# Turning the next expert's rows in halves of 64 rows behind the bias products

**Profile.** How to read it: one execution, slowest core, us unless ns; L and a number is a source line. 1 busy time by engine, 2 the same in 40 slices (tenths; PEclk the granted TensorE clock), 3 DMA queues, 4 the chain that set the end, 5 groups by cost and what they waited for, 6 DMA issues and landing times. The chain is left out here.

```text
span 1806.9 us, 23517 instructions
## 1 busy us (share of the span) xinstructions
PE 1685.8 (93%) x8030; PEld 1329.4 (74%) x8030; DVE 1370.4 (76%) x1430; ACT 1139.3 (63%) x1156; POOL 214.8 (12%) x236
## 2 busy tenths in 40 slices
PE   5999887889999669999999999999999999999995
PEld 4658654448887558888888888888888888888884
DVE  3269676552344638999999999999999999999993
ACT  3443456552233247777777777777777777777773
POOL 0000000000000220211121111112111111211110
PEclk9999988689999589999999999999999999999998
DMA  7312200012244378999999999999999999999991
GB/s 227 121 36 56 97 1 24 1 46 95 96 135 181 148 236 311 368 379 365 364 376 375 363 369 377 370 367 376 373 373 367 374 377 365 371 373 369 360 375 24
DMA packets 107202, 468.10 MB, mean 259 GB/s; under 512 B 17595, under 2 KB 19835, under 8 KB 74380
## 3 DMA queue, kind: packets, MB, share of 16 engines
q1 hardware_dynamic: 93696, 442.54, 64.7%
q0 software_dynamic: 11344, 24.32, 5.3%
q10 hardware_dynamic: 2108, 0.53, 0.1%
HBM read 459.82 MB, written 23.11 MB: 267 GB/s over the span
## 5 line engine op out<-in xcount | busy, mean ns | idle before, releaser
L1845 DVE TENSOR_TENSOR lo<-raw,hi 128x2048 fp32r<-128x2048 f32 x384 | 868.6, 2293 | 93.2 <-ACT hi L1661 91.2
L1661 ACT ACTIVATE hi<-raw 128x2048 fp32r<-128x2048 f32 x384 | 732.7, 1917 | 153.2 <-PE bank L1448 151.5
L1446 PE MATMUL bank<-hi,xT_hi 128*128 128x512 f32 x1024 | 407.0, 398 | 10.4 <-issue 6.0
L1448 PE MATMUL bank<-hi,xT_lo 128*128 128x512 f32 x1024 | 401.5, 392 | 0.0
L1447 PE MATMUL bank<-lo,xT_hi 128*128 128x512 f32 x1024 | 400.9, 392 | 0.0
L1446 PEld LDWEIGHTS bank<-hi,xT_hi 128*128 128x128 f32 x1024 | 194.0, 189 | 49.6 <-issue 6.4
L1448 PEld LDWEIGHTS bank<-hi,xT_lo 128*128 128x128 f32 x1024 | 193.6, 189 | 41.3
L1447 PEld LDWEIGHTS bank<-lo,xT_hi 128*128 128x128 f32 x1024 | 194.0, 189 | 38.6
L1446 PE MATMUL bank<-hi,aT_hi 128*128 128x512 f32 x512 | 203.9, 398 | 2.6 <-DVE aT_lo L1850 2.6
L1448 PE MATMUL bank<-hi,aT_lo 128*128 128x512 f32 x512 | 200.0, 391 | 0.0
L1447 PE MATMUL bank<-lo,aT_hi 128*128 128x512 f32 x512 | 199.8, 390 | 0.0
(11 more groups left out here) (281 smaller groups left out, 2015.2 us busy)
## 6 DMA issues: line engine op xcount, KB each, us to landing
raw<-w_gate_up SPq DMA_DIRECT2D x256, 1024.0 KB, 7.5
raw<-w_down SPq DMA_DIRECT2D x128, 1024.0 KB, 7.2
w_raw<-w_in SPq DMA_DIRECT2D x16, 1024.0 KB, 5.1
hankel<-vec_dram POOLq DMA_DIRECT2D x4, 1024.0 KB, 6.3
w_raw<-w_out SPq DMA_DIRECT2D x4, 1024.0 KB, 5.0
x_in<-x SPq DMA_DIRECT2D x4, 512.0 KB, 6.9
x<-x SPq DMA_DIRECT2D x1, 2048.0 KB, 7.6
w_raw<-w_branch_a SPq DMA_DIRECT2D x2, 1024.0 KB, 5.8
```

The source lines that it names most:

```text
L1446: te.matmul(out, a[0], b[0], start=first, stop=False)
L1448: return te.matmul(out, a[1], b[0], start=False, stop=last)
L1661: ac.activation(hi[k][:], raw[slot(s, p, m, RAW)][:], ACT.Copy).then_inc(unit_hi, 1)
L1845: ve.tensor_tensor(lo[k][:], raw[slot(s, p, m, RAW)][:], hi[k][:].bitcast(F32), ALU.subtract).then_inc(unit_lo, 1)
```

**Timings so far.**

- time, median of 3: 1812.99 us (1810.74 to 1815.02)
- the profiled execution's own time: 1809.07 us
- its span: 1806.9 us
- mean granted TensorE clock: 0.959
- TensorE (PE) busy: 1685.8 us, 93%
- VectorE (DVE) busy: 1370.4 us, 76%
- ScalarE (ACT) busy: 1139.3 us, 63%
- GpSimd (POOL) busy: 214.8 us, 12%

**Computes.**

```
def run_block(args):
    tok, g, e = args
    xb = x_pad[tok]                              # rows x 1024
    hu = xb @ w_gate_up[e] + b_gate_up[e]        # 1024 -> 2048
    y = clamped_swiglu(hu) @ w_down[e] + b_down[e]
    return y * g[:, None].astype(y.dtype)
```

**Modification.** The rows of expert s+1 are turned directly behind the bias products of step s. They are turned in halves: rows 0 to 63 into bank 6, rows 64 to 127 into bank 7, each half with eight transposes on 64 rows of the array, the halves taking turns. Each bank then holds 64 tokens of all eight column blocks, so ScalarE and VectorE write with another access pattern. They split these rows behind unit 11 instead of ahead of unit 8. The activations are turned as before. The first two experts' rows are turned in halves too. So are the rows in `more_rows_out` of the branch for experts with over 128 rows.

```diff
+    def turned(dst, b, tokens_apart):
+
+        if tokens_apart:
+            return dst[:, :, b * HD:(b + 1) * HD], bank[:, 6 + b, :].rearrange("p (c q) -> p c q", c=DC)
+        return dst[:, 4 * b:4 * b + 4, :], bank[:, 6 + b, :].rearrange("p (c q) -> p c q", c=4)
...
+        def transpose_half(dst, src, c, half):
+
+            r = slice(half * HD, half * HD + HD)
+            return te.matmul(dst, src[r, c * P:(c + 1) * P], ident[r, r], is_transpose=True, start=True, stop=True)
+
+        def x_out(src, event):
+
+            for c in range(8):
+                for b in range(2):
+                    m = transpose_half(bank[:, 6 + b, c * HD:(c + 1) * HD], src, c, b)
+                    if c == 7:
+                        m.then_inc(event, 1)
+
         def x_transpose(e_round, p, event, first=False):
             te.wait_ge(gathered[p], e_round)
-            rows_out(event, xg[p], first)
+            if not first:
+                te.wait_ge(rowsT_lo, event)
+            te.nop(nofuse=True)
+            x_out(xg[p], rowsT_made)
...
                 if m == ACT_TURN and act_turn is not None:
                     act_turn()
-                if m == X_TURN and x_turn is not None:
-                    x_turn()
                 k = slot(s, p, m, SPLIT)
...
             te.wait_ge(late_cols, 3 * (s + 1))
             add_bias(pick[p]).then_inc(hu_made, 1)
+            if x_turn is not None:
+                x_turn()
...
-        def rows_hi(event, dst):
+        def rows_hi(event, dst, of_x):
             for b in range(2):
                 ac.wait_ge(rowsT_made, event + b + 1)
-                ac.activation(dst[:, 4 * b:4 * b + 4, :], bank[:, 6 + b, :].rearrange("p (c q) -> p c q", c=4), ACT.Copy)\
-                    .then_inc(rowsT_hi, 1)
+                ac.activation(*turned(dst, b, of_x), ACT.Copy).then_inc(rowsT_hi, 1)
 
...
                 if m == ACT_ROWS_AT:
-                    rows_hi(4 * s, aT_hi)
-                if m == X_ROWS_AT and not last:
-                    rows_hi(4 * s + 2, xT_hi[1 - p])
+                    rows_hi(4 * s, aT_hi, False)
                 split(s, p, m)
+            if not last:
+                rows_hi(4 * s + 2, xT_hi[1 - p], True)
             sigmoid(s)
...
-        def rows_lo(event, dst, dst_hi):
+        def rows_lo(event, dst, dst_hi, of_x):
             for b in range(2):
                 ve.wait_ge(rowsT_hi, event + b + 1)
-                ve.tensor_tensor(dst[:, 4 * b:4 * b + 4, :], bank[:, 6 + b, :].rearrange("p (c q) -> p c q", c=4),
-                                 dst_hi[:, 4 * b:4 * b + 4, :].bitcast(F32), ALU.subtract).then_inc(rowsT_lo, 1)
+                low, both = turned(dst, b, of_x)
+                ve.tensor_tensor(low, both, turned(dst_hi, b, of_x)[0].bitcast(F32), ALU.subtract).then_inc(rowsT_lo, 1)
...
                 if m == ACT_ROWS_AT:
-                    rows_lo(4 * s, aT_lo, aT_hi)
-                if m == X_ROWS_AT and not last:
-                    rows_lo(4 * s + 2, xT_lo[1 - p], xT_hi[1 - p])
+                    rows_lo(4 * s, aT_lo, aT_hi, False)
                 split(s, p, m)
-            swiglu(s, p, between=11)
+            split(s, p, 11)
+            if not last:
+                rows_lo(4 * s + 2, xT_lo[1 - p], xT_hi[1 - p], True)
+            swiglu(s, p)
 
```

More of the change, by code:

```diff
@@ L1225, in moe @@
     AHEAD = 2
-    ACT_TURN, X_TURN = 2, 5
-    ACT_ROWS_AT, X_ROWS_AT = ACT_TURN + 3, X_TURN + 3
+    ACT_TURN = 2
+    ACT_ROWS_AT = ACT_TURN + 3
     def first_unit(s):
@@ L1597, in more_rows_out @@
         def more_rows_out(n, src, first):
[L1599 to L1602, removed]
+            if first:
+                te.nop(nofuse=True)
+                x_out(src, more_rowsT)
+            else:
+                for b in range(2):
+                    for c in range(4):
+                        i = transpose(bank[:, 6 + b, c * P:(c + 1) * P], src[:, (4 * b + c) * P:(4 * b + c + 1) * P])
+                    i.then_inc(more_rowsT, 1)
             te.wait_ge(more_rows_lo, 4 * n + (2 if first else 4))
@@ L1692, in scalar @@
             split(0, 0, m)
-        rows_hi(0, xT_hi[0])
-        rows_hi(2, xT_hi[1])
+        rows_hi(0, xT_hi[0], True)
+        rows_hi(2, xT_hi[1], True)
         for m in range(4, GU):
@@ L1732, in scalar @@
         y_rows(NE - 2, 0)
-        rows_hi(4 * NE - 2, aT_hi)
+        rows_hi(4 * NE - 2, aT_hi, False)
         split(NE, 0, 3)
@@ L1740, in rows @@
                     ac.wait_ge(more_rowsT, 4 * n + (0 if first else 2) + b + 1)
-                    ac.activation(dst[:, 4 * b:4 * b + 4, :], bank[:, 6 + b, :].rearrange("p (c q) -> p c q", c=4), ACT.Copy)\
-                        .then_inc(more_rows_hi, 1)
+                    ac.activation(*turned(dst, b, first), ACT.Copy).then_inc(more_rows_hi, 1)
             def splits(first, last):
@@ L1868, in vector @@
             split(0, 0, m)
-        rows_lo(0, xT_lo[0], xT_hi[0])
-        rows_lo(2, xT_lo[1], xT_hi[1])
+        rows_lo(0, xT_lo[0], xT_hi[0], True)
+        rows_lo(2, xT_lo[1], xT_hi[1], True)
         for m in range(4, GU):
@@ L1894, in vector @@
             split(NE, 0, m)
-        rows_lo(4 * NE - 2, aT_lo, aT_hi)
+        rows_lo(4 * NE - 2, aT_lo, aT_hi, False)
         split(NE, 0, 3)
@@ L1901, in rows @@
                     ve.wait_ge(more_rows_hi, 4 * n + (0 if first else 2) + b + 1)
-                    ve.tensor_tensor(dst[:, 4 * b:4 * b + 4, :], bank[:, 6 + b, :].rearrange("p (c q) -> p c q", c=4),
-                                     dst_hi[:, 4 * b:4 * b + 4, :].bitcast(F32), ALU.subtract).then_inc(more_rows_lo, 1)
+                    low, both = turned(dst, b, first)
+                    ve.tensor_tensor(low, both, turned(dst_hi, b, first)[0].bitcast(F32), ALU.subtract).then_inc(more_rows_lo, 1)
             def splits(first, last):
```

**Outcome.** Change in run time: -0.72%.

| | before | after |
|---|---|---|
| median | 1812.64 us (1809.29 to 1815.02, 5 runs) | 1797.84 us (1795.64 to 1802.74, 5 runs) |
| ratio to before | | 0.9928, 95% interval 0.9906 to 0.9949 |
| span of the profiled execution | 1806.9 us | 1795.7 us |
| mean granted TensorE clock | 0.959 | 0.957 |
| TensorE busy | 1685.8 us | 1674.9 us |

The account below looks back on a forecast made before the run. TensorE was taken to bound the expert stage. Replacing a 0.885 us turn by 0.7 us saves 0.185 us a step, 5.6 us in 30; about 0.3 us for each of two first-expert turns leaves 5: 1808 us, range 1798 to 1825.

Parts of the forecast that it names:

- TensorE sets the pace, and no other engine takes the gain back: Expert stage: TensorE busy all 36.00 us of a window; the next expert's first low part, ending near 1244.7, just fits before 1245.43.
- The change of form is already paid at the bias: Behind the bias products: the array already changes form there, with products stopping at 1233.43 and the bias load starting at 1233.74.
- The two halves work side by side: At the bias: four loads end within 0.30 us and four products within 0.73 us, so both row halves work at once.
- the size of the half turn: Behind the bias: eight pairs of half transposes at 0.085 us, 0.7 us in all, against 0.885 for the old turn.
- the first expert's two turns: In the stream: these two turns change array form there, at about 0.3 us each, leaving 5 us of the 5.6 saved.
- The case for a slower kernel: Behind the bias: halves run one after the other, sixteen taking 1.36 us; 1828 us; slower by over 0.2% had chance 0.25.

**Why the prediction was right in direction and too small in size.**

The prediction said 1808 us, a gain of 5 us, in a range of 1798 to 1825. Measured were 1797.84 us against 1812.64 for the kernel before, a ratio of 0.9928 (0.9906 to 0.9949): some 13 us, at the very edge of the range. The direction came from the right mechanism, but the size did not.

**The main cause.** In the expert stage every step's time is the sum of what TensorE does; it was busy for all of a window of 36 us. What a block of work costs is told here as the time that it adds to TensorE's stream of 512-column products. Before the change, the turn of the next expert's rows cost 0.885 us and the four bias products, which use 64 rows of the array each, 0.855 us. After it, both together cost 1.355 us. The 0.385 us saved, in 30 steps, are 11.6 us; between the first and the last turn of the activations the stage became 12.1 us shorter. The saving needs two things at once. The half transposes must alternate between the two row halves of the array, and they must stand where the array already has the 64-row form.

- *Full transposes at the new place* took 1809.45 us against 1811.45 for the kernel before (ratio 0.9986): the place and the later splitting of the rows by ScalarE and VectorE alone gave 0.055 us a step.
- *Alternating half transposes at the old place* took 1811.03 us (ratio 0.9999): the change of form and back cost 0.345 us of the 0.385 that the halves save.
- *Half transposes at the new place, all of one half first*, took 1808.86 us (ratio 0.9982): the turn cost 0.80 us instead of 0.50.

**TensorE sets the pace, and no other engine takes the gain back: held.** From 900 to 1760 us of the changed kernel TensorE waited for no engine and no transfer, while ScalarE waited for TensorE 200 times. The prediction had VectorE finish the low part of the next expert's first weight unit some 0.7 us ahead of its use; it had 1.4 us to spare, partly because the turn itself delays that use.

**The change of form is already paid at the bias: held.** The load of the first half transpose stands right behind the last bias load, with no idle time ahead of it. With the halves in mid-stream there were 0.35 us of idle time ahead of the first load. The Trainium skill, in "TensorEngine Tiling (Array Packing)", section "Key Properties", says that changing the tiling mode empties TensorE, and changing only the tile doesn't. The trace agrees: 0.345 us for the way in and back, and no idle time between bias and halves.

**The two halves work side by side: held.** The prediction read it from the four bias loads that end within 0.30 us. In the changed kernel eight half transposes start within 0.19 us, where all on one half only four do: a pair every 0.06 us instead of one. With one half after the other the halves still overlapped in the middle, so the turn cost 0.80 us instead of 0.50 and not twice as much. The Trainium skill, in "TensorE: Matmul & The Clock Gate", section "Part 3: Packing small matmuls — row/col tiling", says that a weight load overlaps running matmuls only where its row group is another one. The two orders agree with it in direction, but this trace doesn't bear out the "only": in the stream on all 128 rows a load starts at 1193.66 us while the product that started at 1193.55 is recorded as running for 0.50 us. Loads and streaming were not timed apart, so which of the two sets the 0.06 us is open. Alternating the halves also alternates the two banks that are written, and no run separates these.

**The step that was off: the size of the half turn.** The prediction put a pair of halves at 0.085 us and the turn at 0.7 us. It had split the 0.11 us of a full transpose evenly into load and streaming, and halved only the streaming. No row showed that split. The trace gives 0.0625 us for a pair and 0.50 us for the turn, so the turn saved 0.385 us a step and not 0.185.

**A second term was off: the first expert's two turns.** They were to cost 0.6 us more, each with its own change of form in the stream. The one in mid-stream cost 0.855 us against 0.885 before: the cheaper halves paid for the change of form. With both terms as measured, the prediction's own sum would have been 11.6 us.

**The case for a slower kernel was off by the same mistake.** There sixteen transposes one after the other were to take 1.36 us, at 0.085 each, and the kernel 1828 us. With all eight of one half first, 0.80 us and 1808.86 us were measured. No run had the halves wholly one after the other. At the 0.062 us between two on one half, sixteen would take 1.0 us and the kernel some 3 us more than before; that is an estimate from the trace.

**What the trace doesn't settle.** The medians differ by 14.8 us and the ratio gives 13.1 us, while the steps give 11.6 us and the spans of the two profiled executions differ by 11.2 us. The interval of the ratio, 9 to 17 us, holds them all; no further cause was looked for.

**What to carry to other kernels.**

Where a small block of work uses half the array's rows, look for other small blocks that can take the same form and put them directly beside it: going in and out of the form cost 0.345 us here, nearly all of the 0.385 that the halves saved. In that form, let neighbouring instructions alternate between the two halves; with the place given, that took a block of sixteen transposes from 0.80 to 0.50 us. Any one of the steps without the others moved the time by 0.2% or less, so testing them singly would have dropped them all.

**What the runs showed of the hardware.**

- A half transpose handles half the data of a full one, with the same 128 columns of weights to load. With all neighbours on one half, one started every 0.062 us, against 0.109 for full ones. The prediction had 0.085 us.
- Alternating between the halves doubled the rate: a pair also took 0.062 us. The average of the other order, 0.80 us for sixteen or 0.050 us each, hides this. There the first transpose of the second half starts 0.18 us before the last one of the first half.
- The weight loads of gate-up landed 9.0 us after their issue in the changed kernel, 7.5 us before (medians of 256 loads), although in a window of 36 us the rate hardly moved, from 374 to 377 GB/s. This goes with the place of turn and splitting, and hardly with the speed: it was 8.5 to 8.7 us in the three other kernels with the turn behind the bias, and 7.6 us with the halves in mid-stream. From 900 to 1760 us of the changed kernel TensorE waited for none of these loads.
